# A decoder layer on eight cores: spatial products spread over a stage, attention steps reordered, a bias row moved between two idle groups

### What does this kernel compute?

```python
h = x @ w_in + b_in                      # (4, 4096, 1024) @ (1024, 5632)
q, k, v, z, gate_a, gate_g = split(h)
y_a = sliding_window_attention(q, k, v, sinks) @ w_br_a     # window 128, 16 heads, 4 kv heads
u, vv = split(gelu(z))
vv = layer_norm(vv)
mixed = einsum('gts,bnsgd->bntgd', tril(w_s), vv) + b_s     # chunks of 128, 8 groups
y_g = (u * mixed) @ w_br_g
mix = sigmoid(gate_a) * y_a + sigmoid(gate_g) * y_g
x = layer_norm(ALPHA * x + mix @ w_out)
x = layer_norm(ALPHA * x + relu(x @ w_up)**2 @ w_down)
```

### What does the change do?

Three things change. A new generator `middle` lists the stage between the z products and the attention for all three engines: one spatial product now follows each dense piece of eight products, all of half 0 first and then half 1, where before two stood together and the pairs alternated with fewer pieces. The two banks of the spatial products now alternate by group index instead of by half. In an attention step, the first scores come behind the first dense piece, and VectorE does the dense work of a step before it reads the denominator (`dn_`). In the start, the bias row stands between 12 and 8 products of zeros, where it stood behind 24, and two clearings of a buffer (`vx`) come behind three later VectorE steps. The part of `act_order` and `dve_order` that follows `middle` is cut here.

```diff
+def middle(g):
+    sps = [("sp", gi, th) for th in range(2) for gi in range(8)]
+    ks = [("k", c, ip) for c in range(2) for ip in K_PARTS[g]]
+    vs = [("v", b0) for b0 in V_FROM[g]]
+    qs = [("q", e, 0) for e in range(8)]
+    zus = [("zu", e, th) for e in range(8) for th in range(2)]
+    if g == 0:
+        yield from zus[:12]
+        yield ("cbias",)
+        yield zus[12]
+        for u in zus[13:] + ks + vs + qs:
+            yield u
+            if sps and u[1:] not in ((0, "h"), (1, "h")):
+                yield sps.pop(0)
+    else:
+        for i in (6, 7):
+            yield ("zv", i, 0)
+            yield ("zv", i, 1)
+            yield zus[2 * i - 8]
+            yield zus[2 * i - 7]
+        for n, u in enumerate(zus[8:] + ks + vs + qs):
+            yield u
+            if sps and n >= 3:
+                yield sps.pop(0)
...
 def pe_order(g):
     if g == 0:
         yield ("busy", 0)
+        yield ("bias",)
         yield ("busy", 1)
-        yield ("bias",)
...
+    yield from middle(g)
     steps, rest = att_parts()
     for t in range(NT):
-        if t < NU and t % 2 == 0:
+        if 0 < t < NU and t % 2 == 0:
             yield ("S", t)
         yield from steps[t][0]
+        if t == 0:
+            yield ("S", t)
...
 def dve_order(g):
-        yield from [("warm",), ("ones",), ("zero",), ("mhalf",), ("vx", 0), ("vx", 1), ("vx", 2), ("vx", 3)]
-        yield from [("x00",), ("bzv",), ("w00",), ("hg",)]
+        yield from [("warm",), ("ones",), ("zero",), ("mhalf",), ("vx", 0), ("vx", 1)]
+        yield from [("x00",), ("bzv",), ("w00",), ("hg",), ("vx", 2), ("vx", 3)]
...
-        if 0 <= t - 2 < NU and t - 2 not in T_ON_ACT:
-            yield ("ct", t - 2)
+        yield from dense(steps[t][0])
         if 0 <= c < NU:
             yield ("dn_", c)
-        yield from dense(steps[t][0])
-        if 0 <= c < NU:
             yield ("rc", c)
             yield ("ml", c)
         yield from dense(steps[t][1])
...
         elif kind == "sp":
-            banks[u] = 6 + u[2]
+            banks[u] = 6 + u[1] % 2
...
-                        for _ in range(12):
+                        for _ in range(12 if u[1] == 0 else 8):
...
                         if t >= 2:
                             dve.wait_ge(*at("act", g, "ex", t - 2, sub))
+                        else:
+                            dve.wait_ge(*at("dve", g, "sb", 7, 1))
```

More of the change, by code:

```diff
@@ L75, in pe_order @@
                 yield ("zp", th, half, kp, b4)
[L76 to L80, removed]
-    else:
[L82 to L85, removed]
+    else:
+        for i in range(6):
+            yield ("zv", i, 0)
+            yield ("zv", i, 1)
             if i >= 4:
@@ L160, in act_order @@
         yield ("w00",)
-    zg = [("zg", blk) for blk in range(NB)]
     if g == 0:
[L163 to L166, removed]
-    else:
-        for i in range(11):
-            if i < 8:
-                yield zg[i]
+        for blk in range(NB):
+            yield ("zg", blk)
+    else:
+        for i in range(6):
+            yield ("zg", i)
             if i >= 3:
@@ L173, in act_order @@
                 yield ("zu", i - 3, 1)
-    for c in range(2):
-        for ip in K_PARTS[g]:
+    for u in middle(g):
+        if u[0] == "zu" and (g == 0 or u[1] >= 3):
+            yield u
+            if g and u[2] and u[1] < 5:
+                yield ("zg", u[1] + 3)
+        elif u[0] == "k":
+            if g and u[1:] == (0, 0):
+                yield ("vh", 0)
             for half in range(2):
                 for i in range(2):
[L178 to L189, removed]
+                    yield ("kx",) + u[1:] + (half, i)
+        elif u[0] == "v":
+            if u[1]:
+                yield ("vl", u[1])
+            yield ("vh", u[1])
+        elif u[0] == "q" and u[1:] not in Q_ON_DVE:
+            yield ("qx",) + u[1:]
     def dense(part):
@@ L257, in dve_order @@
             yield ("cb", gi)
+        yield ("sk0",)
+        yield ("sk1",)
     else:
@@ L272, in dve_order @@
         yield ("zn", 7)
[L273 to L290, removed]
+    for u in middle(g):
+        if u[0] == "sp":
+            yield ("sa",) + u[1:]
+            yield ("sb",) + u[1:]
+        elif u[0] == "v":
+            yield ("vx2", u[1])
+        elif u[0] == "q" and u[1:] in Q_ON_DVE:
+            yield ("qx",) + u[1:]
     def dense(part):
@@ L430, in plan_banks @@
             ring, i = list(range(6)), 0
-        if kind == "S" and u[1] == 0:
+        if u == ("q", 0, 1):
             ring, i = [6, 7], 0
@@ L610, in tq_ @@
         def tq_(g, gi, th):
-            return scr[:, (16 * g + 2 * gi + th) % 3, :]
+            return scr[:, (16 * g + 8 * th + gi) % 3, :]
         def ms_(g, t):
@@ L1197, in _ @@
                         dve.wait_ge(*at("dve", 0, "cb", gi))
-                        if 2 * gi + th >= 3:
-                            dve.wait_ge(*at("dve", g, "sb", (2 * gi + th - 3) // 2, (2 * gi + th - 3) % 2))
+                        no = 8 * th + gi
+                        if no >= 3:
+                            dve.wait_ge(*at("dve", g, "sb", (no - 3) % 8, (no - 3) // 8))
                         if g:
-                            i = (16 * g + 2 * gi + th) % 3
+                            i = (16 * g + no) % 3
                             n = 8 * g - 1 - (8 * g - 1 - i // 2) % 3
```

### Where does the old version spend its time?

The page is one execution under the profiler, slowest core; times in us unless marked ns, Lnnn a source line. Parts: engine busy times, 40 slices in busy tenths (PEclk is TensorE's granted clock), DMA queues, the critical chain, the costliest instruction groups (busy, mean ns, idle before and its releaser), DMA issues.

```text
span 1024.7 us, 17116 instructions; the slowest of 8 cores (1023.2 to 1024.7 us)
## 1 busy us (share of the span) xinstructions
PE 1003.6 (98%) x5910; PEld 495.6 (48%) x5910; DVE 574.6 (56%) x1204; ACT 387.3 (38%) x621; POOL 106.6 (10%) x177
## 2 busy tenths in 40 slices
PE   8999999999999999999999999999999999999996
PEld 3446555544444444444444645555444444444443
DVE  4877667746785312344486827775486842134354
ACT  0447777731324200331133657775223430023212
POOL 4120000000110000001122000000010100010024
PEclk9999999999999999999999999999999999999998
DMA  9996244253788903953196622544277565087022
GB/s 156 181 185 113 30 72 67 43 145 71 139 144 152 149 6 46 163 80 83 62 183 115 107 42 43 84 75 86 68 136 133 83 124 82 1 126 121 1 83 82
DMA packets 20630, 98.85 MB, mean 96 GB/s; under 512 B 2369, under 2 KB 3265, under 8 KB 12098
## 3 DMA queue, kind: packets, MB, share of 16 engines
q0 software_dynamic: 13200, 73.14, 46.1%
q1 hardware_dynamic: 7346, 24.61, 7.1%
HBM read 162.50 MB, written 8.39 MB: 167 GB/s over the span
## 4 chain that ended last, share of the span: by engine, by line
PE 93%; DVE 3%; issue 2%; ACT 0%; POOL 0%; DVEq 0%; POOLq 0%; ACTq 0%
PE ps L718 62%; PE ps L936 21%; PE ps L762 3%; PE ps L848 2%; PE ps L835 1%; DVE scr L1248 1%; PE ps L739 1%; PE ps L914 1%; PE ps L879 1%; PE ps L869 1%; PE ps L870 1%; PE ps L793 1%; DVE scr L1204 1%; POOL scr L1497 0%; DVE den L1277 0%
## 5 line engine op out<-in xcount | busy, mean ns | idle before, releaser
L718 PE MATMUL ps<-reg,ring 128*128 128x512 bf16 x1536 | 344.7, 379 | 0.3 <-issue 0.3
L718 PE MATMUL ps<-xT_s,ring 128*128 128x512 bf16 x1104 | 251.2, 377 | 0.0
L718 PEld LDWEIGHTS ps<-reg,ring 128*128 128x128 bf16 x1536 | 147.5, 98 | 173.5 <-issue 2.6
L936 PE MATMUL ps<-ring,reg 128*128 128x512 bf16 x992 | 214.8, 379 | 0.0
L1078 ACT ACTIVATE scr<-ps 128x512 f32<-128x512 f32 x128 | 76.2, 597 | 255.8 <-PE ps L718 252.5
L718 PEld LDWEIGHTS ps<-xT_s,ring 128*128 128x128 bf16 x1104 | 103.2, 98 | 115.0 <-issue 2.8
L936 PEld LDWEIGHTS ps<-ring,reg 128*128 128x128 bf16 x992 | 97.1, 98 | 117.0
L1343 DVE SCALAR_TENSOR_TENSOR reg<-ps,scr 128x512 bf16<-128x512 f32 x128 | 88.3, 691 | 113.5 <-ACT scr L1078 113.5
L1426 POOL TENSOR_TENSOR lst<-lst,mhalf 128x1 f32<-128x1 f32 x48 | 45.1, 939 | 327.2 <-DVE lst L1113 226.9
L1248 DVE CUSTOM_DVE_ANT_1 scr<-ps,lnbuf 128x384 f32<-128x384 f32 x128 | 65.7, 551 | 21.6 <-PE ps L835 21.3
L1445 POOL DMA_DIRECT2D ring<-wst x62 | 34.1, 554 | 357.7 <-PE ps L718 225.3
(11 more groups left out here) (113 smaller groups left out, 853.9 us busy)
## 6 DMA issues: line engine op xcount, KB each, us to landing
ring<-wst POOLq DMA_DIRECT2D x62, 1024.0 KB, 11.1
regK<-x SPq DMA_DIRECT2D x16, 512.0 KB, 6.0
y<-scr SPq DMA_DIRECT2D x15, 512.0 KB, 2.6
lnbuf<-lnrep SPq DMA_DIRECT2D x4, 1024.0 KB, 10.1
xT_s<-xt POOLq DMA_DIRECT2D x2, 1024.0 KB, 21.5
ring<-wz POOLq DMA_DIRECT2D x2, 1024.0 KB, 10.5
ring<-wz POOLq DMA_DIRECT2D x7, 256.0 KB, 17.4
xT_s<-xt POOLq DMA_DIRECT2D x7, 256.0 KB, 15.9
```

The lines of the kernel that those rows point to most:

```text
L718: r = eng.matmul(out, lhsT=lhs(k), rhs=rhs(k), start=(k == 0), stop=(k == 7))
L936: r = eng.matmul(ps[:, b + half, :], lhsT=hreg[fi // 8][:, th, fi % 8, bb * 128:(bb + 1) * 128], rhs=wd(g, fh * 4 + qt)[:, fi % 4, half * ...
```

### How long did it take before?

| What | Value |
|---|---|
| time of the kernel, median | 1026.22 us |
| the profiled execution's time, and its span in the trace | 1026.22 us, 1024.7 us |
| spans of the eight cores | 1023.2 to 1024.7 us |
| TensorE (PE) busy | 1003.6 us (98%) |
| VectorE (DVE) busy | 574.6 us (56%) |
| ScalarE (ACT) busy | 387.3 us (38%) |
| share of TensorE in the chain that ended last | 93% |
| mean granted TensorE clock, core 7 | 0.995 |

### Faster or slower?

Change in run time: +0.73%.

The changed kernel took 1033.59 us (median, 1032.85 to 1034.18) against 1026.13 us before: a ratio of 1.0073, 95% interval 1.0053 to 1.0092. It is 7.5 us slower. The profiled execution's span is 1032.2 us.

A forecast was written before the change was run, and what follows sets the result against it. The prediction took TensorE to bound the kernel, busy for 98% of the span. Gains of some 2.2 us (start), 1.5 us (middle) and some 1.5 us (attention) summed to about 5 us: 1021.2 us, range 1017.5 to 1025.5.

The forecast's parts named there:

- waits in the middle: Between z products and attention: spatial products waited 1.6 us for their banks; nearly all, 1.5 us, was counted as won.
- The argument about room: In the middle: one product behind each piece of eight gives VectorE about the time its two steps need; 1.5 us.
- the start: At the kernel's start: fewer products of zeros, no bias-copy wait and half a clock drop give some 2.2 us.
- the attention: In the attention: scores waited 3.1 us and values 2.5 us; a third was counted as won, some 1.5 us.
- four products of zeros fewer: At the start: four products of zeros go, about 0.20 us each at full clock, so 0.8 us.
- no wait for the bias copy: At the start: first products on data waited 0.51 us for VectorE's bias copy, which should now be done by then.
- a drop of the clock: Behind the bias row: clock at 0.56 for 3.9 us; full clock would save 1.7 us, about half counted, 0.9 us.
- The loss through later denominators: In the attention: later denominators hold up value products by a few tenths of a microsecond in 64 units, near 1030 us.

### Why was the prediction wrong?

It forecast 1021.2 us, a gain of 5 us, and the kernel lost 7.5 us.

**The main cause.** The change also moved VectorE's two short steps on the attention sinks ahead of its steps of the spatial products (`sk0` and `sk1`), where they had stood behind all of them. Their input, a load of 4 KB, lands only 44.2 us after its issue at 36.23 us. VectorE idled 16.04 us for it with the spatial products waiting behind, TensorE stood still for 14.03 us when its two banks were full, and 2.6 us more went on products at a granted clock of 0.50 to 0.64 after that pause. With these two steps alone put back the kernel took 1017.48 us, 16.1 us less. The same move alone, in the kernel before, cost 14.3 us (1040.48 us). With the move kept but the load issued at 2.80 us it took 1018.32 us.

**The step that failed.** The forecast counted nearly all of the 1.6 us of waits in the middle as won, because one spatial product behind each piece of eight leaves VectorE time for its two steps. It weighed the durations of the steps on each engine and overlooked that another step had moved ahead of them, and that this step waits for a load. That the move was there could be read in the full change, though it is not among the three things by which the change was described; that the load lands at 81.7 us could be read in the trace of the kernel before, where the step ran at 94.24 us and hid it. The change wanted it at 64.5 us. The sum lacked a term of 16.1 us to the slow side. The rest of it was too small: 5 us forecast, 8.7 us measured once the two steps stood behind again.

**The argument about room was right.** With the two steps out of the way no spatial product waited for its bank any more, where 1.6 us had been waited before. Of the 8.7 us that the kernel then won over the one before, 2.2 us were the start and 3.5 us the attention, each by a run with that part put back; the other 3.0 us, by subtraction, are the middle and what the parts do together. The forecast had 1.5 us for the middle. No run tried the middle alone, so what the 3.0 us hold beside the 1.6 us of waits stays open.

**The start was sized well, in part by luck.** The forecast was some 2.2 us: four products of zeros fewer, no wait for the bias copy, and half of a drop of the clock. Measured alone, it is 2.2 us. But the drop, counted at half, went altogether: the stretch from 13.1 to 17.0 us stands at a granted clock of 0.56 before and 1.00 after on the slowest core, and with the old start alone put back four of the eight cores fell again. Part of that was paid to waits that the sum did not have, for weights that TensorE now reaches before they land: 0.24 and 0.39 us on the slowest core of the changed kernel, 0.74 and 0.38 us on that of the kernel with the two steps put back.

**The attention was undersized.** The forecast gave the reordered steps 1.5 us, a third of what scores and values waited, for fear that a later read of the denominator would hold up the values. Measured alone, it is 3.5 us by the medians and 2.4 us between the two profiled executions. Values waited 2.5 us for VectorE before and 0.8 us after, scores 3.1 us for the maxima before and 0.7 us after, and the 1.0 us for ScalarE before the first scores went too; 1.8 us came back as a new wait of dense products for ScalarE. The loss through later denominators, the strongest way to the slow side that the forecast named, did not come; its own sum was loose as well, since a few tenths of a microsecond in 64 units are more than the 9 us from 1021 to 1030 us, which make 0.14 us in each.

**How the long wait reaches TensorE.** VectorE's timeline has nothing between 64.5 and 80.54 us, though it had two finished spatial products to read: it ran its list in order, and the wait at its head held all behind it. The Trainium skill says, in "Trainium Architecture — The Big Picture", section "What this means for kernel authors", that an engine does not block another unless a semaphore stands between them. The trace agrees: while VectorE stood, TensorE ended a dense piece, ran the second spatial product and one more dense piece, and stopped at 67.86 us, at the bank that the third spatial product shares with the first.

**Why so small a load takes so long.** From 36.0 to 80.5 us the 16 DMA engines were busy for nearly all of the time, 86.2% with the queue of GpSimd, mostly loads of 1 MB of weights, and 14.5% with the queue that holds the load of the sinks. In that stretch the load, issued at 36.23 us, took 44.2 us; issued at 2.80 us, it took 11.7 us. The Trainium skill says, in "DMA: Bandwidth & Descriptors", section "Issuing engines are not separate DMA queues", that transfers issued from different engines end on the same 16 DMA engines and interleave there. The trace fits that, with both queues at work on the 16 engines at once. But full engines alone don't make 44.2 us: they were 95% busy in the 11.7 us of the early load too. How much came from the weights and how much from the loads ahead of it on its own queue was not tried.

### What carries over to other kernels?

When a list of an engine is reordered, look first at what each moved step waits for, then at how long it runs: a step of 0.17 us cost 16 us, because its load landed 16 us after its new place. A wait that the old trace doesn't show may only be hidden, so compute each load's landing (issue plus time to land) and hold it against the new start of the step. Where a bundle of changes loses, put back one part at a time: here one moved pair hid a gain of 8.7 us.

### What did the runs show of the hardware?

Issued between 36 and 40 us, the 4 KB load took 42.3 to 44.2 us from issue to landing in the six kernels that issue it there; issued at 2.80 us, it took 11.7 us. And a pause of TensorE costs more than its length: after 14.03 us without a product the granted clock stood at 0.50 for the first 2.70 us, and at 0.64 for the next 3.50 us, which made the loss 2.6 us longer in all. At the start, in each of the three profiled executions with the bias row behind 24 products of zeros, four of the eight cores fell to a granted clock of 0.56 to 0.73 from 13.1 to 17.0 us, and four did not; in the four with the row between 12 and 8 products, none of the eight did. The row's place, the four products fewer and the two moved clearings were only tried together, so which of them keeps the clock up is not shown.
